# Decay steps moved ahead of the query work, FoX values with V as the loaded operand, and another order of the tail

## The edit

Decay steps: decay_e, decay_u and decay_f stand behind the first two query pieces, the values of the last block and the exponential's table load later. FoX values: fox_v is loaded and both parts of pt move as one 256-wide operand; the result is the transposed output in two halves of 128 columns, which ScalarE copies to SBUF (copy_out), and two float32 matmuls against both_rows (two stacked identities) turn and sum it (gather). Branch outputs: the order of WO and its banks change. Memory keys: both tiles' norms are made in one step. MLP: g_mlp goes from the turned hm to the split of w_mlp_up, and the two squares become one. Many AFTER rows are reordered; a part is shown.

```diff
-WO = [(1, 0), (0, 0), (0, 1), (1, 1), (2, 0), (2, 1)]
+WO = [(1, 0), (1, 1), (0, 0), (0, 1), (2, 0), (2, 1)]
 AFTER = {
-    ("qf", 0): [],
-    ("qf", 1): [("decay_e",)],
-    ("qf", 2): [("dup", 7), SPLIT],
-    ("qf", 3): [],
-    ("qa", 0): [("decay_u",), ("raw", J_QF), ("decay_f",), ("turn", "job", 7), ("ssq", J_QF), SPLIT],
-    ("qa", 1): [SPLIT, ("lay_keys", 0), ("lay_keys", 1), ("gate_bias",)],
-    ("qa", 2): [("decay_mm",), ("dup", J_QF)],
-    ("qa", 3): [("decay_rows",)],
-    ("qm", 0): [("turn", "job", J_QF), ("raw", J_QA), SPLIT],
+    ("qf", 0): [("decay_e",), ("decay_u",)],
+    ("qf", 1): [("dup", 7), ("decay_f",)],
+    ("qf", 2): [("late_values",)],
+    ("qf", 3): [("raw", J_QF), ("turn", "job", 7), ("ssq", J_QF)],
+    ("qa", 0): [("decay_mm",), ("lay_keys", 0), ("lay_keys", 1), ("exp_table",)],
+    ("qa", 1): [("decay_rows",), ("gate_bias",)],
+    ("qa", 2): [("dup", J_QF), SPLIT],
+    ("qa", 3): [],
+    ("qm", 0): [("raw", J_QA), SPLIT, ("turn", "job", J_QF)],
...
-    ("wo", 1, 0, 0): [SPLIT, ("values", 9), ("out", 9)],
-    ("wo", 1, 0, 1): [("exp", 10), ("turn", "oT", 0), ("merge", 1, 0), SPLIT, ("turn", "probs", 10)],
-    ("wo", 0, 0, 1): [SPLIT, ("merge", 0, 0)],
-    ("wo", 1, 1, 1): [SPLIT, ("merge", 1, 1), ("merge", 0, 1)],
-    ("wo", 2, 0, 0): [("merge", 2, 0), SPLIT, ("room", "o_tok"), ("room", "oT_fox"), ("room", "gate0")],
-    ("wo", 2, 1, 0): [SPLIT, ("turn", "merged", 0), ("merge", 2, 1)],
+    ("wo", 1, 0, 0): [("values", 9), SPLIT, ("exp", 10)],
+    ("wo", 1, 0, 1): [("out", 9), SPLIT, ("turn", "probs", 10)],
+    ("wo", 1, 1, 0): [SPLIT, ("merge", 1, 0)],
+    ("wo", 1, 1, 1): [("turn", "oT", 0), ("values", 10), SPLIT],
+    ("wo", 0, 1, 1): [("merge", 0, 1)],
+    ("wo", 2, 0, 1): [("merge", 2, 0), SPLIT],
+    ("wo", 2, 1, 0): [("turn", "merged", 0), SPLIT],
...
 def fox_steps(n):
+    out = [("gather", s - 2), ("out", s - 2)] if 2 <= s <= FOX_H else []
+    ends = s % 4 == 3 and s < FOX_H
     if odd:
-        return [("exp", s)] + ([("lay_keys", s + 2)] if s + 2 < FOX_H else []) + ([("values", s - 1)] if s else []), []
-    return ([("out", s - 2)] if s >= 2 else []) + ([("turn", "probs", s - 1)] if s else []), [("scores", s)] if s < FOX_H else []
+        first = [("exp", s)] + ([("lay_keys", s + 2)] if s + 2 < FOX_H else []) + ([("values", s - 1)] if s else [])
+        return first, out if ends else []
+    first = ([("copy_out", s - 2)] if s >= 2 else []) + ([("turn", "probs", s - 1)] if 1 <= s <= FOX_H else []) + ([("scores", s)] if s < FOX_H else [])
+    return first, [] if ends else out
...
-            heads = [(s // 2, [(c, fox_v[:, c, s]) for c in range(NB)])]
+            for c in range(NB):
+                last = mm(bank[:, 0:2 * P].rearrange("p (i q) -> p i q", i=2), fox_v[:, c, s], pt[:, :, c], start=c == 0, stop=c == NB - 1)
+            last.then_inc(valued, 1)
+            return
...
+    elif what == "gather":
+        s, = a
+        pe.wait_ge(parted, s + 1)
+        pe.wait_ge(masks_ready, 6)
+        for i in range(2):
+            last = mm(psum[:, out_bank(s), 2 * P:2 * P + HD], o_both[:, i], both_rows[:], start=i == 0, stop=i == 1)
+        last.then_inc(gathered, 1)
...
+    elif what == "copy_out":
+        s, = a
+        act.wait_ge(valued, s + 1)
+        if s:
+            act.wait_ge(gathered, s)
+        copy(o_part[:].rearrange("p g d -> p (g d)"), psum[:, out_bank(s), 0:2 * P]).then_inc(parted, 1)
...
-            copy(o_part[:, 0], bank[:, s // 2, HD:P], scale=stat[:, s, RINV, 0:1]).then_inc(parted, 1)
-            ve.scalar_tensor_tensor(out=o_tok[:, s * HD:(s + 1) * HD], in0=bank[:, s // 2, 0:HD], scalar=stat[:, s, RINV, 0:1],
-                                    in1=o_part[:, 0], op0=ALU.mult, op1=ALU.add).then_inc(outed, 1)
+            ve.tensor_scalar(o_tok[:, s * HD:(s + 1) * HD], psum[:, out_bank(s), 2 * P:2 * P + HD], stat[:, s, RINV, 0:1], None,
+                             ALU.mult).then_inc(outed, 1)
...
-        copy(hi, landed).then_inc(w_hi_done, 1)
+        if PIECES[n][0] == "up":
+            copy(hi, landed, scale=up_gain(n)).then_inc(w_hi_done, 1)
+        else:
+            copy(hi, landed).then_inc(w_hi_done, 1)
...
-        tt(lo, landed, hi.bitcast(F32), ALU.subtract).then_inc(w_lo_done, 1)
+        lo_of(lo, landed, up_gain(n) if PIECES[n][0] == "up" else None, hi).then_inc(w_lo_done, 1)
...
-    elif what == "residual":
-        nc.scalar.activation(relu[:, cols], x_own[:, cols], ACT.Square, accum_out=mlp_ssq[:, half:half + 1]).then_inc(mlp_squared, 1)
+    elif what == "mlp_square":
+        act.wait_ge(resid, 2)
+        nc.scalar.activation(relu, x_own[:], ACT.Square, accum_out=mlp_ssq[:, 0:1]).then_inc(mlp_squared, 1)
```

More of the change, by code:

```diff
@@ L155 @@
     ("gate", 1, 5): [SPLIT, ("dup", J_QA)],
-    ("gate", 1, 6): [SPLIT, ("load_mem",)],
+    ("gate", 1, 6): [("load_mem",)],
     ("gate", 1, 7): [("gate_out", 1), SPLIT, ("load_bias",)],
+    ("gate", 2, 0): [SPLIT, SPLIT],
     ("gate", 2, 1): [SPLIT, ("turn", "job", J_QA), ("values", 7), ("ssq", J_QM)],
-    ("gate", 2, 2): [SPLIT, ("out", 7), ("x_prev",), ("mem_gain", 0)],
-    ("gate", 2, 3): [SPLIT, ("turn", "oT", 1), ("dup", J_QM), ("mem_gain", 1)],
+    ("gate", 2, 2): [SPLIT, ("x_prev",), ("mem_gain", 0)],
@@ L161 @@
+    ("gate", 2, 3): [("gather", 7), ("out", 7), ("dup", J_QM), SPLIT, ("mem_gain", 1)],
     ("gate", 2, 4): [SPLIT, ("mem", 0)],
[L162 to L174, removed]
@@ L182 @@
-    ("wo", 2, 0, 0): [("merge", 2, 0), SPLIT, ("room", "o_tok"), ("room", "oT_fox"), ("room", "gate0")],
-    ("wo", 2, 1, 0): [SPLIT, ("turn", "merged", 0), ("merge", 2, 1)],
+    ("gate", 2, 5): [SPLIT, ("mem", 1)],
+    ("gate", 2, 6): [("turn", "job", J_QM), ("turn", "oT", 1), ("sigmoid", 1), ("sigmoid", 0)],
+    ("gate", 2, 7): [("gate_out", 2), SPLIT, SPLIT],
+    ("swakv", 0): [SPLIT, ("room", "fox_k7")],
+    ("swakv", 1): [("raw", J_KA), ("ssq", J_KA), SPLIT, ("swav",)],
+    ("memk", 0): [SPLIT, ("sigmoid", 2), ("room", "gate_bias"), ("room", "raw_q")],
@@ new lines @@
+    ("memk", 1): [("dup", J_KA), SPLIT],
+    ("memk", 2): [("turn", "job", J_KA), SPLIT, ("bias_mask",)],
+    ("memk", 3): [SPLIT, ("raw", J_KM), ("raw", J_KM + 1), ("scores", 8), ("ssq", J_KM), ("ssq", J_KM + 1)],
+    ("memv", 0): [SPLIT, ("exp", 8)],
+    ("memv", 1): [("dup", J_KM), ("dup", J_KM + 1), ("turn", "probs", 8), ("scores", 9), SPLIT],
+    ("memv", 2): [("exp", 9), ("values", 8), ("turn", "job", J_KM), ("turn", "job", J_KM + 1), ("out", 8), SPLIT],
+    ("memv", 3): [("turn", "probs", 9), ("memv",), ("scores", 10), SPLIT, ("room", "raw_late"), ("room", "q_hi"), ("room", "q_lo"), ("room", "mem_hi"), ("room", "mem_lo")],
@@ new lines @@
+    ("wo", 1, 0, 0): [("values", 9), SPLIT, ("exp", 10)],
+    ("wo", 1, 0, 1): [("out", 9), SPLIT, ("turn", "probs", 10)],
+    ("wo", 1, 1, 0): [SPLIT, ("merge", 1, 0)],
+    ("wo", 1, 1, 1): [("turn", "oT", 0), ("values", 10), SPLIT],
+    ("wo", 0, 0, 0): [("out", 10), SPLIT, ("merge", 1, 1), ("room", "swa_kv"), ("room", "dup"), ("room", "probs"), ("room", "pt0"), ("room", "pt1"), ("room", "vm")],
+    ("wo", 0, 0, 1): [SPLIT, ("turn", "oT", 2), ("merge", 0, 0)],
+    ("wo", 0, 1, 0): [SPLIT],
@@ L184 @@
+    ("wo", 0, 1, 1): [("merge", 0, 1)],
+    ("wo", 2, 0, 0): [("room", "o_tok"), ("room", "oT_fox"), ("room", "gate0")],
+    ("wo", 2, 0, 1): [("merge", 2, 0), SPLIT],
+    ("wo", 2, 1, 0): [("turn", "merged", 0), SPLIT],
+    ("wo", 2, 1, 1): [("merge", 2, 1), SPLIT],
     ("wout", 0, 0): [SPLIT, ("room", "oT0"), ("room", "oT1"), ("room", "gate2")],
     ("wout", 0, 1): [SPLIT, ("turn", "merged", 1)],
+    ("wout", 1, 0): [SPLIT],
+    ("wout", 1, 1): [SPLIT],
     ("wout", 0, 2): [SPLIT, ("room", "merged")],
-    ("wout", 0, 3): [SPLIT, ("residual", 0)],
+    ("wout", 0, 3): [("residual", 0), SPLIT],
@@ L208, in fox_steps @@
     s, odd = divmod(n - PIECES.index(("gate", 0, 0)), 2)
-    if not 0 <= s <= FOX_H or (odd and s == FOX_H):
+    if not 0 <= s <= FOX_H + 1 or (odd and s >= FOX_H):
         return [], []
+    out = [("gather", s - 2), ("out", s - 2)] if 2 <= s <= FOX_H else []
+    ends = s % 4 == 3 and s < FOX_H
     if odd:
-        return [("exp", s)] + ([("lay_keys", s + 2)] if s + 2 < FOX_H else []) + ([("values", s - 1)] if s else []), []
-    return ([("out", s - 2)] if s >= 2 else []) + ([("turn", "probs", s - 1)] if s else []), [("scores", s)] if s < FOX_H else []
+        first = [("exp", s)] + ([("lay_keys", s + 2)] if s + 2 < FOX_H else []) + ([("values", s - 1)] if s else [])
+        return first, out if ends else []
+    first = ([("copy_out", s - 2)] if s >= 2 else []) + ([("turn", "probs", s - 1)] if 1 <= s <= FOX_H else []) + ([("scores", s)] if s < FOX_H else [])
+    return first, [] if ends else out
 def make_timeline():
@@ L251, in make_timeline @@
         tl.append(("use", n))
-        before, after = fox_steps(n)
+        first, last = fox_steps(n)
         others = AFTER.get(PIECES[n], [SPLIT])
```

(54 more changed lines are left out.)

78 lines of the change are left out of this document (40 added, 38 removed).

## The program it belongs to

```
h = rmsnorm(x, g_mix);  proj = h @ w_in              # 1024 -> 5896 columns
qa, ka, va, qf, kf, vf, fl, qm, gates = split(proj)
ya = sliding_window_attention(norm(qa), norm(ka), va, sinks, rel_bias) @ w_o_swa
c  = cumsum(log_sigmoid(fl + b_forget))              # FoX: decay between key and query
p  = softmax(norm(qf) @ norm(kf).T / 8 + c_q - c_k)  # causal, 8 heads of 64
yf = (p @ vf) @ w_o_fox
ym = memory_attention(norm(qm), norm(mem_k), mem_v) @ w_o_mem
x  = x + (sum over the branches of sigmoid(gate) * y) @ w_out
hm = rmsnorm(x, g_mlp)
x  = x + square(relu(hm @ w_mlp_up)) @ w_mlp_down
```

## Baseline

| | us |
|---|---|
| median of 3 runs (range) | 392.45 (392.16 to 393.59) |
| the profiled execution | 391.78 |
| its span, slowest core | 389.7 |
| TensorE busy / VectorE busy / ScalarE busy | 364.1 / 296.3 / 244.6 |

### Profiler output for the unedited kernel

How to read it: one execution, slowest core, us unless ns; L and a number is a source line. 1 busy time by engine, 2 the same in 40 slices (tenths; PEclk the granted TensorE clock), 3 DMA queues, 4 the chain that set the end, 5 groups by cost and what they waited for, 6 DMA issues and landing times.

```text
span 389.7 us, 5330 instructions; the slowest of 8 cores (386.8 to 389.7 us)
## 1 busy us (share of the span) xinstructions
PE 364.1 (93%) x1928; PEld 308.2 (79%) x1928; DVE 296.3 (76%) x391; ACT 244.6 (63%) x367; POOL 73.7 (19%) x88
## 2 busy tenths in 40 slices
PE   6799999999997699999998998999789999999996
PEld 6799999999953367888877787778567888888884
DVE  1666564555554897889999878879978999998891
ACT  2556553644336347577678965685568888787870
POOL 2404342883420600004053122000000000000000
PEclk9699999999999899999999999989999999999999
DMA  7991344458998869698699994699999999999601
GB/s 115 293 318 44 107 149 108 161 156 254 245 304 243 230 180 262 187 300 225 198 249 298 311 280 130 141 308 286 295 329 347 295 362 292 317 346 314 278 3 54
DMA packets 32997, 90.77 MB, mean 233 GB/s; under 512 B 3587, under 2 KB 6828, under 8 KB 32716
## 3 DMA queue, kind: packets, MB, share of 16 engines
q1 hardware_dynamic: 30428, 85.20, 71.9%
q10 hardware_dynamic: 2544, 5.24, 5.2%
HBM read 87.80 MB, written 2.11 MB: 231 GB/s over the span
## 4 chain that ended last, share of the span: by engine, by line
PE 49%; DVE 23%; ACT 9%; DMA 7%; issue 4%; SPq 4%; POOL 3%; ACTq 0%; DVEq 0%
PE psum L625 15%; PE psum L627 14%; PE psum L626 14%; DVE w_lo L1351 7%; DMA xt_slot_landed<-in_x_feat 4%; ACT w_hi L1106 3%; PE psum L856 3%; DMA w_landed<-in_w_in 3%; DVE pt L1312 2%; POOL head_rstd L1030 2%; DVE stat L1462 2%; SPq L905 1%; SPq L900 1%; DVE dup L1398 1%; POOL head_rstd L1028 1%
## 5 line engine op out<-in xcount | busy, mean ns | idle before, releaser
L1351 DVE TENSOR_TENSOR w_lo<-w_landed,w_hi 128x1024 fp32r<-128x1024 f32 (+2 forms) x126 | 152.6, 1242 | 24.0 <-ACT w_hi L1106 22.9
L1106 ACT ACTIVATE w_hi<-w_landed 128x1024 fp32r<-128x1024 f32 (+2 forms) x127 | 129.8, 1052 | 32.0 <-PE psum L627 16.2
L625 PE MATMUL psum<-w_hi,xt_slot_hi 128*128 128x384 f32 x168 | 55.0, 327 | 0.4 <-DVE xt_slot_lo L1342 0.4
L627 PE MATMUL psum<-w_hi,xt_slot_lo 128*128 128x384 f32 x168 | 54.2, 323 | 0.0
L626 PE MATMUL psum<-w_lo,xt_slot_hi 128*128 128x384 f32 x168 | 54.2, 322 | 0.0
L1028 POOL TENSOR_SCALAR head_rstd<-head_ssq 128x8 f32<-128x8 f32 (+1 forms) x14 | 8.2, 586 | 136.4 <-DVE head_ssq L1385 136.3
L625 PE MATMUL psum<-w_hi,xt_own_hi 128*128 128x512 f32 (+3 forms) x80 | 30.8, 385 | 3.1 <-DVE w_lo L1351 2.4
L625 PEld LDWEIGHTS psum<-w_hi,xt_slot_hi 128*128 128x128 f32 x168 | 32.0, 190 | 1.0 <-DVE xt_slot_lo L1342 0.6
L626 PEld LDWEIGHTS psum<-w_lo,xt_slot_hi 128*128 128x128 f32 x168 | 32.0, 191 | 0.0
L627 PEld LDWEIGHTS psum<-w_hi,xt_slot_lo 128*128 128x128 f32 x168 | 32.0, 191 | 0.0
L627 PE MATMUL psum<-w_hi,xt_own_lo 128*128 128x512 f32 (+3 forms) x80 | 29.3, 367 | 0.0
(11 more groups left out here) (252 smaller groups left out, 757.7 us busy)
## 6 DMA issues: line engine op xcount, KB each, us to landing
w_landed<-in_w_in SPq DMA_DIRECT2D x38, 512.0 KB, 6.5
w_landed<-in_w_mlp_up SPq DMA_DIRECT2D x32, 512.0 KB, 19.7
w_landed<-in_w_mlp_down SPq DMA_DIRECT2D x32, 512.0 KB, 19.7
w_landed<-in_w_mem_kv SPq DMA_DIRECT2D x8, 512.0 KB, 11.3
w_landed<-in_w_out SPq DMA_DIRECT2D x8, 512.0 KB, 11.4
w_landed<-in_w_in SPq DMA_DIRECT2D x7, 516.0 KB, 11.8
row_slot<-in_x_rows SPq DMA_DIRECT2D x7, 512.0 KB, 7.0
xt_slot_landed<-in_x_feat SPq DMA_DIRECT2D x6, 512.0 KB, 5.3
```

Source lines behind the costliest of these rows:

```text
L625: mm(out, a_hi, b_hi, start=first, stop=False)
L627: return mm(out, a_lo, b_hi, start=False, stop=last)
L1106: copy = lambda out, src, **scale: nc.scalar.activation(out, src, ACT.Copy, **scale)
L1351: tt(lo, landed, hi.bitcast(F32), ALU.subtract).then_inc(w_lo_done, 1)
```

## A guess before measuring

In the gates TensorE was taken as the bound, with VectorE close behind and limiting what is paid out; 3.2 + 2.0 + 1.3 = 6.5 us off 392.45 gave 385.95, about 386.0 us, range 381.0 to 391.0.

## Measured

Run time went down by 3.8%.

| | before | after |
|---|---|---|
| median time, us | 392.45 (392.16 to 393.59) | 377.84 (377.16 to 378.29) |
| ratio | | 0.9618, 95% interval 0.9598 to 0.9639 |
| the profiled execution / its slowest core's span | 391.78 / 389.7 | 377.56 / 375.8 |
| TensorE / VectorE / ScalarE busy | 364.1 / 296.3 / 244.6 | 356.5 / 296.9 / 245.3 |

The kernel is 3.8% faster: the medians differ by 14.6 us (392.45 to 377.84), and 6.5 were forecast. TensorE's busy time fell by 7.6 us and VectorE's did not fall.

A forecast was written before the change was run, and what follows sets the result against it.

The forecast's parts named there:

- FoX values: In the gates: eight 256-wide matmuls and a gather replace 1.78 us a head, saving 0.56 each; 3.2 us counted in all.
- Decay first: In the query stretch: decay steps run during the first query pieces, against TensorE's 2.6 us wait for logf_r; 2.0 us counted.
- Tail: At 250 to 300 us: reordering removes TensorE's waits for a merge, out of about 5.6 us of gaps; 1.3 us counted.
- The scaled w_lo of the up pieces: In the MLP's 32 up pieces: VectorE's scaled low-part split takes perhaps 0.04 us more each.
- the MLP stays as it is: The MLP's 64 pieces of six matmuls run at full rate, so no gain was counted there.
- The strongest way to slower: Dearer w_lo and the gather's ScalarE round trip make the MLP wait, gates gain nothing: 395.5 us; chance of slower 0.08.

## Afterwards

### Why the forecast had the direction and missed the size

The main cause of the 14.6 us (392.45 to 377.84) is the order of small steps on ScalarE and VectorE, which removed waits of TensorE; TensorE's smaller work in the FoX values is the lesser part. From the first query matmul on, TensorE's idle time fell by 9.3 us on the median core (15.8 to 6.5) and its busy time by 6.2. Of the 6.2 about 3.0 lie in the gates, where the values are (71.9 to 68.9), and 1.9 in the query stretch (25.3 to 23.4), where the clock no longer fell. After TensorE's last matmul the changed kernel needs 1.1 us more than before (4.4 against 3.3); why stays open. Put back one at a time, the tail cost 7.2 us, the query stretch 4.7 and the old form of the values 3.4, by the median span of the cores whose mean clock was 0.98 or more. By that measure the whole change is worth 12.6 us against the kernel before as run beside them (386.8 to 374.2), and 14.3 against its execution profiled with the result (388.5). The three add up to 15.3. The parts are therefore not independent, or the 1.7 us between the two occasions hide in them; the runs do not tell which.

- *FoX values: 1.78 us a head become 0.92 for the matmuls and 0.30 for the gather, 4.5 us over eight heads, of which 3.2 are paid out.* Right in mechanism, and near in size. The 0.30 was a guess, and the cut from 4.5 to 3.2 had no working of its own. The trace has 0.95 and 0.37, so 3.7 over eight heads; with the old form put back alone a median core took 3.4 us more (377.6 against 374.2). What the 16 loads cost is seen in their starts: in the kernel before a load of a 128-column operand began every 0.11 us through the whole head, and 16 x 0.11 is its 1.78. The Trainium skill ("TensorE: Matmul & The Clock Gate", section "LDWEIGHTS (loading the stationary operand)") gives the columns over 1.2 as nanoseconds for such a load, 107 ns at 128; the trace agrees in the starts, 0.11 us apart (each load is recorded as lasting 0.19, so two overlap). Half as many loads, each with 256 columns to stream behind it, is what the change buys. The gates with the local keys together became only 1.9 us shorter (74.8 to 72.9), less than the values' form alone gives back. TensorE's busy time fell there by 3.0 us, but it waits 2.2 us for a query norm's product (dup), and on four cores 1.2 to 1.3 us for VectorE's gate sums ahead of the memory keys, where it waited 1.6 and 0.2 before. On the other four cores the clock fell to a mean of 0.98 instead, and the same work took 1.3 us longer.

- *Decay first: TensorE waited 2.6 us for logf_r, part of the gap belongs to landing weights, so 2.0.* This is one of the two steps that failed. The gap did belong to landing weights, but by way of ScalarE's order and not of the transfers' speed. The split of the first gate piece, which nobody needs before 140 us, waited 5.30 us for its transfer with the decay's logarithm, the queries' copy and their squares behind it. Everything in the stretch hung on it: the 2.6 us for logf_r, the 3.05 us for dup that end at 133.5, and the clock. In the kernel before, with only this split moved behind those steps, the stretch fell from 30.0 to 23.9 us, all of what the change won there (24.3). With the whole old order in the changed kernel it was 30.3 again. In the kernel before, the chain of waits that ended last showed it ahead of time (start, length, what):

```profile
107.73 12.17 DMA w_landed<-in_w_in
119.92 1.06 ACT w_hi L1106
121.01 1.23 DVE w_lo L1351
122.64 1.28 ACT L1225
```

It goes from a weight transfer over that weight's split into a table load of ScalarE. A chain that passes from a transfer into a step which doesn't use what was transferred is a queue, not a dependency. The Trainium skill states the rule behind it ("PSUM — Partial Sum Buffer", section "Engine vs sequencer instructions"): the queues of ScalarE, VectorE and GpSimd are strict first in, first out. By that rule the logarithm can't pass the split, and the trace agrees: it ran 8 us after dec_e before, and 1.6 us after it in the changed kernel.

- *The clock was left out of the sum.* In the kernel before, TensorE's granted clock was 0.89 at 130 to 135 us and 0.77 at 135 to 140 on the slowest core, after a gap of 3.05 us that followed one of 2.6: part of those stretches ran at 1.2 GHz and not 2.4. The last six query matmuls took 5.98 us there (134.87 to 140.85) and 4.75 in the changed kernel (129.86 to 134.61), where the clock stayed at 1.00. The eight transposes ahead of them took 1.36 us there (133.51 to 134.87) and 0.90 in the changed kernel, so about 1.7 us of the stage's gain is the clock's on this core. The tail has more of it: two cores of the kernel before fell to a mean of 0.94 in the branch outputs (29.6 and 29.7 us, against 28.85 on the others), and three others to 0.89 in the w_out stage (15.4 us, against 13.9). None of the changed kernel's did.

- *Tail: 5.6 us of gaps, where VectorE was full, so reordering gives 1.3.* The second step that failed, and the larger. A full VectorE was read as a bound, but what TensorE waited for was one particular operation behind others that were not urgent. With only the branch outputs' rows put back the kernel took 382.98 us, 5.1 more, and TensorE waited 2.0 us ahead of w_out for the turned sum's copy (mT), which stood in VectorE's order behind three splits (3.5 us) of pieces not yet wanted; with only the memory rows put back it took 380.79, 2.95 more, and two waits of 1.6 and 1.1 us for norms and turned keys came back. From the first memory key to the first up matmul the kernel before took 75.0 us on the three cores whose clock did not fall there and 76.1 to 76.7 on the five others, and the changed kernel 68.8 to 68.9 on all, with VectorE's total busy time unchanged (296.3 and 296.9 us). It was full for ten microseconds at a time, and yet nearly the same work in another order left TensorE waiting less.

- *The scaled w_lo of the up pieces adds perhaps 0.04 us each, and the MLP stays as it is.* Right for most cores: the scaled w_lo took 1,279 ns against 1,247 for the unscaled one. ScalarE's scaled w_hi went from 1,050 to 1,146 ns, which was not in the sum. The MLP took 94.1 us against 94.2 on the median core. On three cores it took 0.7 to 2.2 us longer, and on two of them, which were read, ScalarE waits for landing weights there (5.0 and 7.8 us for down pieces and 2.8 and 3.6 for up pieces, none before): with the MLP reached 15 us earlier the transfers seem to have little lead left. In the kernels with one part put back, which reach it later, the MLP took 94.2 us or less on every core profiled at a mean clock of 0.98 or more. That fits, but no run tested it.

- *The strongest way to slower, a round trip of the gather and a VectorE that makes the MLP wait.* It did not come: no gather wait is among TensorE's waits, and its wait for the up pieces' w_lo is 0.3 us in all.

### What to carry to other kernels

Read an idle stretch by asking which operation stood at the head of the queue that ended it, and whether the waiting engine needs that operation. An early split, copy or load whose input has not landed holds up all that is behind it on its engine, and here moving one split back by two pieces in the order made its stage 6.2 us shorter and a median core 4.2 us faster, at the price of a longer wait in the next stage. A share of 9.9 of 10 us on the feeding engine was no bound here on what reordering gave: look for the operation that was waited for, count what stood before it without being urgent, and add to the sum the clock that TensorE loses after a gap.

### What the runs showed of the hardware beside this

VectorE and GpSimd took longer where operations of theirs ran together. In the changed kernel the 32x1024 keys_decay operation of VectorE took 3.25 us beside GpSimd's q_lo product of 2.71 us (123.77 to 126.48), and 1.28 us in its twin at 133.56 with GpSimd idle. Timeline of VectorE, after:

```profile
124.31 3.25 DVE L1509 SCALAR_TENSOR_TENSOR keys_decay<-key_sums,minus_lower,key_sums 32x1024 fp32r<-32x1024 f32 x1
...
133.56 1.28 DVE L1512 SCALAR_TENSOR_TENSOR keys_decay<-key_sums,minus_lower,key_sums 32x1024 fp32r<-32x1024 f32 x1
```

GpSimd's norm of 128x8 took 1.10 and 2.50 us in the kernel before (128.42 to 132.10), where VectorE's splits ran until 130.60, and 0.20 and 1.65 at 121.70 in the changed one, beside smaller operations. The Trainium skill ("GPSIMD Engine Reference", section "8. Key points") says that GpSimd shares its SBUF interfaces with VectorE and that they contend where a VectorE instruction has two SBUF inputs; the keys_decay operation reads two SBUF tensors, and the trace agrees.
